# Low weight parts on GpSimd and depthwise taps in PSUM, in the input projection of a hybrid state-space block

### Which function is being tuned?

```python
def mixer(u, h0_f, h0_b, conv_conf, conv_sc, lp):      # u = modulated tokens @ w_in
    z, conf, sc = ...                                  # slices of u behind x, B, C and dt
    xs, Bm, Cm, dt, A = ssd_inputs(u[..., :SSD_IN], lp['ssd_conv_w'], lp['ssd_conv_b'], lp['dt_bias'], lp['a_log'])
    y, s_f, s_b = ssd_bidir(xs, Bm, Cm, dt, A, h0_f, h0_b)
    y = y + lp['d_skip'][:, None] * xs
    y_ssd = rmsnorm(y.reshape(b, l, SSD_WIDTH) * jax.nn.silu(z), lp['ssd_norm'])
    v, gt = jnp.split(conf, 2, axis=-1)
    y_conf = jax.nn.silu(layernorm(conv_conf(v * jax.nn.sigmoid(gt), lp['conf_w'], lp['conf_b']), lp['ln_g'], lp['ln_b']))
    bg, cg, hh = jnp.split(sc, 3, axis=-1)
    y_sc = bg * conv_sc(cg * hh, lp['sc_w'], lp['sc_b'])
    return jnp.concatenate([y_ssd, y_conf, y_sc], axis=-1), s_f, s_b
```

### Which lines change?

In `mix_in` the low parts of most halves are made by GpSimd in place of VectorE, with a signal of their own (`lo_pool`): halves 2 to 18 ahead of the scan in both layers; then, in the first layer, halves 21 to 25 between the states of the two sequences and 28 to 39 behind them, and in the last layer halves 27 to 39. VectorE keeps halves 19, 20, 26 and 27 in the first layer and 19 to 26 in the last (halves 0 and 1 are split ahead by VectorE as before). TensorE and the loads of the next panels wait for whichever engine made the part. The running sum of the 31 taps is kept in PSUM banks 2 and 3, and only the last tap writes the SBUF tensor `conf`; the scan's state products, which used those banks, go to banks 4 and 5. The 3-tap and the state-space convolutions keep their sums in SBUF.

```diff
@@ -95,6 +95,13 @@
     ins.then_inc(K.lo_done.inc(), 1)
 
 
+def weight_lo_pool(K, pool, slot, half, kn, nth):
+    pool.wait_ge(K.hi_done.sem, K.hi_done.at(nth + 1))
+    ins = K.nc.gpsimd.tensor_tensor(K.wl[:, half, 0:kn, :], K.raw[:, slot, 0:kn, half * P:half * P + P],
+                                    r32(K.wh[:, half, 0:kn, :]), ALU.subtract)
+    ins.then_inc(K.lo_pool.inc(), 1)
+
+
 def split_ahead_act(K, act):
 
     act.wait_ge(K.raw_full[0].sem, K.raw_full[0].own())
@@ -112,11 +119,11 @@
         ins.then_inc(K.lo_done.inc(), 1)
 
 
-def product_half(K, pe, bank, half, kn, xh, xl, tok, first, last, nth, ready=None, after_k=None):
+def product_half(K, pe, bank, half, kn, xh, xl, tok, first, last, nth, ready=None, after_k=None, low=None):
 
 
     t0, tn = tok
-    pe.wait_ge(K.lo_done.sem, K.lo_done.at(nth + 1))
+    pe.wait_ge(*(low or (K.lo_done.sem, K.lo_done.at(nth + 1))))
     for k in range(kn):
         if ready:
             pe.wait_ge(ready[0].sem, ready[0].at(ready[1] + k + 1))
@@ -748,6 +755,14 @@
         self.seqs = (0, 1)
         self.with_y = {0: not last, 1: True}
         self.states = {0: [(0, 0), (1, 0), (1, 1), (0, 1)], 1: [(0, 0), (1, 1)]}
+        self.lo_on_dve = tuple(range(SCAN_AT + 1, SCAN_AT + 9)) if last else (SCAN_AT + 1, SCAN_AT + 2, SCAN_AT + 8, SCAN_AT + 9)
+
+    def low_there(self, K, n):
+
+        on_dve = [i for i in range(n + 1) if i < 2 or i in self.lo_on_dve]
+        if n in on_dve:
+            return K.lo_done.sem, K.lo_done.at(len(on_dve))
+        return K.lo_pool.sem, K.lo_pool.at(n + 1 - len(on_dve))
 
     def unit(self, n):
 
@@ -892,7 +907,8 @@
             asked = 0
             for p in range(NH // 2):
                 panel = w_in_panel(K, layer, p + 2) if p + 2 < NH // 2 else following[p + 2 - NH // 2]
-                sp.wait_ge(K.lo_done.sem, K.lo_done.at(2 * p + 2))
+                sp.wait_ge(*plan.low_there(K, 2 * p))
+                sp.wait_ge(*plan.low_there(K, 2 * p + 1))
                 load_panel(K, sp, p % 2, *panel)
                 if 2 * p == DT_AT + 8:
                     sp.wait_ge(K.cumt_out.sem, K.cumt_out.at(1))
@@ -913,8 +929,15 @@
         def _(pool):
             for pad in (cpad, spc, spx, bpad):
                 nc.gpsimd.memset(pad[:], 0.0).then_inc(K.pads_zero.inc(), 1)
+            for n in range(2, SCAN_AT + 1):
+                if n not in plan.lo_on_dve:
+                    weight_lo_pool(K, pool, n // 2 % 2, n % 2, 8, n)
             turns = states = 0
             for seq in plan.seqs:
+                if seq:
+                    for n in range(SCAN_AT + 1, plan.lo_on_dve[-1]):
+                        if n not in plan.lo_on_dve:
+                            weight_lo_pool(K, pool, n // 2 % 2, n % 2, 8, n)
                 turns += CHUNKS
                 for c, d in plan.states[seq]:
                     pool.wait_ge(K.decay_ready.sem, K.decay_ready.at(1))
@@ -925,6 +948,8 @@
                         ins = nc.gpsimd.tensor_tensor(xw[:, heads, :], xd[:, c, d, heads, :], bh(dec[:, 2 * seq + c, d, heads], GH), ALU.mult)
                         ins.then_inc(K.xw_ready.inc(), 1)
                     states += 1
+            for n in range(plan.lo_on_dve[-1] + 1, NH):
+                weight_lo_pool(K, pool, n // 2 % 2, n % 2, 8, n)
 
         @block.tensor
         def _(pe):
@@ -956,7 +981,7 @@
                         pe.wait_ge(K.st_ready.sem, K.st_ready.at(states))
                         for g in range(2):
                             pe.wait_ge(K.xw_ready.sem, K.xw_ready.at(2 * states + g + 1))
-                            ins = nc.tensor.matmul(K.bank[2 + g][:, :], btm[:, c, g * P:g * P + P],
+                            ins = nc.tensor.matmul(K.bank[4 + g][:, :], btm[:, c, g * P:g * P + P],
                                                    xw[:, GH * g:GH * g + GH, :].rearrange("p h n -> p (h n)"), start=True, stop=True)
                         ins.then_inc(K.state_mm.inc(), 1)
                         states += 1
@@ -1035,7 +1060,7 @@
                 elif n > 1:
                     product_half(K, pe, K.bank[n % 2], n % 2, 8, lambda k: uh[:, k, :], lambda k: ul[:, k, :],
                                  FULL if kind == "xbc" else part, True, True, n, None,
-                                 scan_step if SCAN_AT <= n < Z_AT else None)
+                                 scan_step if SCAN_AT <= n < Z_AT else None, plan.low_there(K, n))
                 if n == DT_AT - 1:
 
                     pe.wait_ge(K.dtw_ready.sem, K.dtw_ready.at(1))
@@ -1216,7 +1241,7 @@
                         dve.wait_ge(K.state_mm.sem, K.state_mm.at(states + 1))
                         for g in range(2):
                             half = target[:, d, GH * g:GH * g + GH, :].rearrange("p h n -> p (h n)")
-                            ins = V.tensor_tensor(half, half, K.bank[2 + g][:, :], ALU.add) if prev else V.tensor_copy(half, K.bank[2 + g][:, :])
+                            ins = V.tensor_tensor(half, half, K.bank[4 + g][:, :], ALU.add) if prev else V.tensor_copy(half, K.bank[4 + g][:, :])
                         ins.then_inc(K.st_ready.inc(), 1)
                         states += 1
                         yield
@@ -1287,13 +1312,13 @@
 
 
                 for k in steps:
-                    for i, (out, src, weights, bias) in enumerate(tensors):
+                    for i, (out, total, src, weights, bias) in enumerate(tensors):
                         if k == 0:
-                            ins = nc.vector.tensor_scalar(out, src(k), weights(k), bias, ALU.mult, ALU.add)
+                            ins = nc.vector.tensor_scalar(total, src(k), weights(k), bias, ALU.mult, ALU.add)
                         else:
 
                             dve.wait_ge(K.dve_step.sem, K.dve_step.own(len(tensors) - 1 - (i if signal else 0)))
-                            ins = nc.vector.scalar_tensor_tensor(out, src(k), weights(k), out, ALU.mult, ALU.add)
+                            ins = nc.vector.scalar_tensor_tensor(out if signal else total, src(k), weights(k), total, ALU.mult, ALU.add)
                         ins.then_inc((signal or K.dve_step).inc(), 1)
 
             def conf_taps(pair, k):
@@ -1303,6 +1328,7 @@
                     weights = lambda k, t=t: par[:, 1, 4 * k + t:4 * k + t + 1]
                     bias = par[:, 2, 72 + t:73 + t]
                     tensors.append((conf[:, t, p0:p0 + pn].rearrange("p (r c) -> p r c", c=GRID),
+                                    K.bank[2 + t % 2][:, 0:pn].rearrange("p (r c) -> p r c", c=GRID),
                                     lambda k, t=t: cpad[:, t % 2, p0 // GRID:, k:k + GRID], weights, bias))
                 taps(tensors, [k], K.conv_done if k == CONF_TAPS - 1 else None)
 
@@ -1318,7 +1344,7 @@
                     conf_taps(pair, k)
 
             for n in range(NH + 2):
-                if 2 <= n < NH:
+                if n in plan.lo_on_dve:
                     weight_lo(K, dve, n // 2 % 2, n % 2, 8, n)
                 if n == 2:
                     dve.wait_ge(K.dtw_hi.sem, K.dtw_hi.at(1))
...
+        K.lo_pool = signal("lo_pool")
```

More of the change, by code:

```diff
@@ L1361, in _ @@
                         weights, bias = lambda k: par[:, 2, 84 + 4 * k + j:85 + 4 * k + j], par[:, 2, 96 + j:97 + j]
-                        ctx = (M.ys[:, j, 0:CTX], lambda k: spc[:, buf, k:k + CTX], weights, bias)
-                        lat = (M.ys[:, j, CTX:TOK], lambda k: spx[:, buf, k * GRID:k * GRID + CTX], weights, bias)
+                        ctx = (M.ys[:, j, 0:CTX], M.ys[:, j, 0:CTX], lambda k: spc[:, buf, k:k + CTX], weights, bias)
+                        lat = (M.ys[:, j, CTX:TOK], M.ys[:, j, CTX:TOK], lambda k: spx[:, buf, k * GRID:k * GRID + CTX], weights, bias)
                         taps([lat] if last else [ctx, lat], range(SC_TAPS))
```

### Where does the old version spend its time?

The page is one execution under the profiler, slowest core; times in us unless marked ns, Lnnn a source line. Parts: engine busy times, 40 slices in busy tenths (PEclk is TensorE's granted clock), DMA queues, the critical chain, the costliest instruction groups (busy, mean ns, idle before and its releaser), DMA issues. The chain is left out here.

```text
span 2441.6 us, 27823 instructions
## 1 busy us (share of the span) xinstructions
PE 2207.5 (90%) x11297; PEld 1842.3 (75%) x11297; DVE 1303.5 (53%) x1795; ACT 1018.9 (42%) x1525; POOL 73.7 (3%) x74
## 2 busy tenths in 40 slices
PE   5999999978888989799999998999996887888998
PEld 4788888856676767588888776888885676777997
DVE  4544454257969843544444345333325688855554
ACT  4544343244465343444343344222323543455443
POOL 0000000010101000100000000000001001000000
PEclk8899999979999989799999997999997999988998
DMA  6454545212233212245554441323321232333553
GB/s 214 139 172 157 167 155 168 94 38 69 88 106 94 78 52 86 80 151 166 163 165 158 157 134 52 104 89 101 121 97 60 69 105 86 105 121 114 182 185 125
DMA packets 282542, 291.00 MB, mean 119 GB/s; under 512 B 8286, under 2 KB 275502, under 8 KB 282414
## 3 DMA queue, kind: packets, MB, share of 16 engines
q1 hardware_dynamic: 281619, 287.04, 36.9%
q10 hardware_dynamic: 795, 2.18, 0.3%
HBM read 288.02 MB, written 1.18 MB: 118 GB/s over the span
## 5 line engine op out<-in xcount | busy, mean ns | idle before, releaser
L93 DVE TENSOR_TENSOR split<-raw,split 128x1024 fp32r<-128x1024 f32 (+1 forms) x368 | 442.7, 1203 | 746.8 <-ACT split L85 746.7
L85 ACT ACTIVATE split<-raw 128x1024 fp32r<-128x1024 f32 (+1 forms) x368 | 382.8, 1040 | 907.7 <-PE bank L126 895.1
L124 PE MATMUL bank<-uh,split 128*128 128x512 f32 (+1 forms) x1344 | 491.2, 365 | 1.2 <-DVE split L93 1.2
L125 PE MATMUL bank<-ul,split 128*128 128x512 f32 (+1 forms) x1344 | 490.7, 365 | 0.0
L126 PE MATMUL bank<-uh,split 128*128 128x512 f32 (+1 forms) x1344 | 489.2, 364 | 0.0
L126 PEld LDWEIGHTS bank<-uh,split 128*128 128x128 f32 x1344 | 253.1, 188 | 42.0
L124 PEld LDWEIGHTS bank<-uh,split 128*128 128x128 f32 x1344 | 253.2, 188 | 40.9 <-issue 1.5
L125 PEld LDWEIGHTS bank<-ul,split 128*128 128x128 f32 x1344 | 253.3, 188 | 37.6
L124 PE MATMUL bank<-mix_uh,split 128*128 128x512 f32 (+1 forms) x608 | 235.5, 387 | 40.7 <-DVE split L93 22.2
L124 PE MATMUL bank<-hh,split 128*128 128x512 f32 (+1 forms) x704 | 256.9, 365 | 1.1 <-DVE split L93 1.1
L125 PE MATMUL bank<-hl,split 128*128 128x512 f32 (+1 forms) x704 | 256.7, 365 | 0.0
(11 more groups left out here) (224 smaller groups left out, 2645.2 us busy)
## 6 DMA issues: line engine op xcount, KB each, us to landing
raw_mod<-in_w_mod SPq DMA_DIRECT2D x64, 1024.0 KB, 5.0
raw<-in_ffn_w_gate SPq DMA_DIRECT2D x44, 1024.0 KB, 5.3
raw<-in_ffn_w_up SPq DMA_DIRECT2D x44, 1024.0 KB, 5.3
raw<-in_w_in SPq DMA_DIRECT2D x40, 1024.0 KB, 5.3
raw<-in_ffn_w_down SPq DMA_DIRECT2D x32, 1024.0 KB, 5.0
raw<-in_w_out SPq DMA_DIRECT2D x16, 1024.0 KB, 5.1
raw<-in_ffn_w_down SPq DMA_DIRECT2D x16, 768.0 KB, 4.3
decay<-cum_rows SPq DMA_DIRECT2D x48, 256.0 KB, 3.6
```

Of the source, the lines that this page charges most:

```text
L85: ins = K.nc.scalar.activation(K.wh[:, half, 0:kn, :], K.raw[:, slot, 0:kn, half * P:half * P + P], ACT.Copy)
L93: ins = K.nc.vector.tensor_tensor(K.wl[:, half, 0:kn, :], K.raw[:, slot, 0:kn, half * P:half * P + P], r32(K.wh[:, half, 0:kn, :]), ALU.su ...
L124: K.nc.tensor.matmul(bank[:, 0:tn], K.wh[:, half, k, :], h, start=first and k == 0, stop=False)
L125: K.nc.tensor.matmul(bank[:, 0:tn], K.wh[:, half, k, :], l, start=False, stop=False)
```

### How long did it take before?

| what | value |
|---|---|
| median of 3 runs | 2444.42 us (2442.3 to 2446.41) |
| the profiled execution's own time | 2443.3 us |
| its span | 2441.6 us |
| TensorE matmul busy | 2207.5 us (90%) |
| VectorE busy | 1303.5 us (53%) |
| ScalarE busy | 1018.9 us (42%) |
| GpSimd busy | 73.7 us (3%) |

### Did it help?

The kernel needs nearly the same time, 0.14% less.

| | before | after |
|---|---|---|
| median of 20 runs each | 2444.82 us (2442.3 to 2451.16) | 2440.97 us (2436.93 to 2445.86) |
| ratio after to before | | 0.9986, 95% interval 0.998 to 0.9992 |
| span of the profiled execution | 2441.6 us | 2435.2 us |
| VectorE busy | 1303.5 us | 1299.9 us |
| GpSimd busy | 73.7 us | 229.1 us |

The change makes the kernel 0.14% faster, about 4 us, where 26 us were forecast. Ratios leave out disturbed runs (one of 3289 us) and differ by up to 0.1% from the quotients of the medians beside them. The two profiled executions differ by 6.4 us, more than the medians: the one after the change is the fastest of its 20. VectorE lost 64 low parts worth 78 us and is as busy as before.

What follows compares the result with a forecast made beforehand. TensorE was taken to idle some 30 us per layer in the input projection because VectorE comes late; 17 us recovered in the first layer and 18 less 9 in the last make 26 us: 2418 us, range 2396 to 2445.

Steps and rivals of the forecast that it cites:

- VectorE pays something back: State-space taps and decay products: beside GpSimd's work a multiply of two SBUF operands takes 1.93 us, otherwise 1.21.
- the 79 us of work from which the forecast started: Input projection: low parts of 1.24 us taken off VectorE, 34 in the first layer (42 us), 30 in the last (37).
- 17 us recovered in the first layer, 18 in the last: Input projection: TensorE's idle time, some 30 us per layer, falls by 17 us in the first layer, 18 in the last.
- A part takes 2.7 us, and halves of 256 columns lose 9 us in the last layer: GpSimd's part plus 1.04 us rounding makes 3.8 us between matmul groups; 18 halves of 2.75 us lose about 0.5 each.
- The 31 taps stay near their old time: The 31 taps, with their sum in PSUM, were expected near their old time despite GpSimd's work beside them.
- If they hold each other up, a part takes 5 us: GpSimd and VectorE delay each other: halves lose 1.5 us at 256 columns, half a microsecond at 512; time about 2460 us.

### Why was the prediction wrong?

**The main cause.** The change took 78 us of work from VectorE and gave about 73 us of it back as waiting. While GpSimd subtracts two SBUF operands, a VectorE operation that reads two tensors from SBUF waits until that is done: a state-space tap went from 0.750 to 1.154 us in the mean, a decay product from 0.684 to 0.906, a gate of z from 0.417 to 1.484. The cost shows without any benefit when GpSimd does 34 idle subtractions beside a VectorE that still makes every low part: 1.3%, about 32 us. It goes when the second operand moves to PSUM: with the state-space taps' sum there too the tap is back at 0.755 us and the kernel takes 2423.85 us in place of 2440.97, while with every low part on VectorE the same edit is worth nothing (2440.41 us with it, 2440.50 without). The Trainium skill bears on this in "SBUF — State Buffer", section "Who interferes with whom": a VectorE instruction with two SBUF inputs contends with a GpSimd instruction that reads SBUF, over a shared port pair that is locked exclusively. This trace agrees: a 128x128 multiply that otherwise takes 0.29 us took 2.48 us beside a part of 2.35 us. What the same waits still cost at the decay products and the gates, where no run took them away, is not shown.

**"VectorE pays something back" is the step that failed.** The forecast named this contention, gave its two prices (1.93 us beside GpSimd's work, 1.21 otherwise) and the operations that it would hit, and then entered it in the sum with no term. The rows allowed one: a wait of up to one GpSimd operation for each part. At 0.7 us, the difference of those two prices, 64 parts would have been 45 us; the traces show 73. Either takes more than half of the 79 us of work from which the forecast started. With the wait taken away at the state-space taps the kernel gained 0.83% on the one before, some 20 us, which is near the 26 of the forecast. So the time stayed inside the range that was given, but the gain was 4 us. And that there was any gain is luck as far as the forecast goes: it comes from the taps' sum in PSUM, for which the sum had no term.

**"17 us recovered in the first layer, 18 in the last".** The forecast took a lighter VectorE to give back this much of TensorE's idle time. VectorE's lateness did hold TensorE up, but little where half of the parts were moved, ahead of the scan. A half is 128 output columns of the projection, 24 matmuls; halves 16 to 19 of the first layer followed each other every 5.5 us before the change, the pace of the matmuls, so there was nothing to gain from their parts. With the state-space taps' sum in PSUM too, so that these taps wait no more, the kernel has the ratio 0.9917 (0.99 to 0.9933); with the parts of halves 2 to 18 simply left on VectorE it has 0.9928 (0.9912 to 0.9943), and these intervals overlap. The traces, one execution each, put the early parts' worth at some 5 us in the first layer (halves 3 to 19 in 104.9 us against 109.5), all of it ahead of half 15, and 1 us in the last (93.9 against 94.7). Most of the gain is that of the 30 parts behind the start of the scan: the whole change lost 3.8 and 7.2 us up to half 19 and gained 8.4 and 6.1 us behind it.

**"A part takes 2.7 us, and halves of 256 columns lose 9 us in the last layer".** The size was near (2.46 us in the mean, 2.41 undisturbed); the loss shows at two of the 18 halves alone. The step took 2.75 us of matmuls as the pace of those halves. In the trace before, halves 28 to 39 of the last layer took 70.3 us, 6.4 us each, so something other than their matmuls set the pace, and a way of 3.5 us from rounding to matmul fits into that. After the change they took 64.3 us. At the head of the last layer, at halves 2 and 3, the slower part does show: from the rounding of half 3 to that of half 4 it took 5.25 us after the change and 5.18 with both sums in PSUM, but 3.35 before and 3.35 with the early parts left on VectorE; TensorE's longest wait for a part there was 2.3 us. From half 17 to 18 and from 18 to 19 of that layer it took 5.8 us each after the change, but 2.7 and 4.0 us both before and with the state-space taps' sum in PSUM, so there the taps' wait was the cause and not the slower part. The Trainium skill's "GPSIMD Engine Reference", section "Key points", has VectorE about twice as fast at elementwise work; the traces agree with 2.41 us against 1.23.

**"The 31 taps stay near their old time"** held: 0.761 to 0.748 us at 512 columns and 0.502 to 0.480 at 256. This half of the change, alone, makes the kernel 0.15% faster, which is the whole of the measured gain. Without it, with the parts on GpSimd and these sums in SBUF, the kernel takes 2475.16 us, 1.34% more than before. What of the 0.15% is the shorter tap and what is the move of the state products to other banks was not separated.

**"If they hold each other up, a part takes 5 us"** named the right mechanism and the wrong victim. GpSimd's part hardly grew (2.41 to 2.54 us in the steady stretch, halves 15 to 19 of the first layer); it was VectorE that waited. The list of waits hides it: TensorE's 11.3 and 12.5 us are put down to GpSimd's part, as that came last. Followed back in this stretch, the part waited for ScalarE's rounding, the rounding stood in ScalarE's program behind a Silu, and the Silu waited about 3.6 us for the delayed taps. Over both layers ScalarE's wait for these taps grew from 37.9 to 69.9 us.

### What carries over to other kernels?

Before work goes from VectorE to GpSimd, list the VectorE operations that will run beside it and count those with two SBUF operands: each of GpSimd's operations can cost VectorE up to about its own length (2.2 us beside a part of 2.35 us in the timeline of the next section), here 73 us in all for 78 saved. Move the second operand of those operations to PSUM first, or leave with VectorE the parts that GpSimd would make beside them: by the ratios the first brought 17 us here and the second 14. Move only what stands on the path: halves that already follow each other at the pace of the matmuls gain nothing from a lighter VectorE.

### What did the runs show of the hardware?

The size of the wait follows GpSimd's operation, not VectorE's. In the timeline of the changed kernel a 128x128 multiply (line 1420) starts with a part and lasts as long as it, while its neighbours of the same size take 0.29 us:

```profile
586.32 0.29 DVE L1418 TENSOR_TENSOR sq<-sq 128x128 f32<-128x128 f32 x1
586.64 2.48 DVE L1420 TENSOR_TENSOR sq<-sq 128x128 f32<-128x128 f32 x1
589.15 0.29 DVE L1422 TENSOR_TENSOR sq<-sq 128x128 f32<-128x128 f32 x1
...
586.63 2.35 POOL L100 TENSOR_TENSOR split<-raw,split 128x1024 fp32r<-128x1024 f32 x1 [9.50 <-ACT split L85]
```

A 128x256 subtraction (line 1351) went from 0.42 to 2.39 us in the same way. A tap that reads one tensor from SBUF and its sum from PSUM did not wait, although its tap weights come from SBUF as well (0.748 us with GpSimd busy, 0.748 with GpSimd idle). A running sum in PSUM cost VectorE no more than one in SBUF: 0.754 against 0.750 us for a state-space tap with GpSimd idle. The exception is the first of the 31 taps, which writes the sum without reading it: at 512 columns, with GpSimd idle, it went from 0.544 to 0.810 us. And the loser is not always VectorE: beside a VectorE that made every low part itself, GpSimd's idle subtractions took 2.37 to 3.39 us, 2.70 in the mean.
